# Values of a neighbourhood attention: two heads on two column halves of TensorE, one output copy and one reciprocal for two heads

## The chip, the cores and the metric

The kernel runs on the 8 cores of one Trainium2 chip. Each core computes 64 of the 512 output tokens and needs no other core. The metric is the device time of the slowest core in microseconds (us), as a median of several executions. Each core has the engines TensorE (PE; its weight loads are listed apart as PEld), VectorE (DVE), ScalarE (ACT), GpSimd (POOL) and SyncE (SP, which here only issues DMAs). They run side by side, each through its own list of instructions in order, and wait for one another by semaphores.

## The reference, cut to what matters

Two transformer blocks follow one another. The part that is changed is the neighbourhood attention of the second block: 16 heads of dimension 64, each query sees a window of 8 by 16 neighbours with a bias, and 256 context tokens besides, under one softmax:

```python
s_loc = einsum('bqhd,biqjhd->bhqij', q_row, k_win) * scale + bias
s_ctx = einsum('bqhd,bkhd->bhqk', q_row, k_ctx) * scale
p = softmax(concatenate([s_loc, s_ctx], axis=-1))
out = einsum('bhqij,biqjhd->bqhd', p_loc, v_win) + einsum('bhqk,bkhd->bqhd', p_ctx, v_ctx)
y = out.reshape(B, L, H * Dh) @ w_o
```

Before it stand the first block and the projections to q, k and v; behind it the product with `w_o`, a norm, a gated feed-forward with a convolution, and the output. All in float32.

## The kernel before, in words

Each core holds 80 queries (8 rows of 10 columns) and 512 keys: 256 tokens of the grid, masked by the bias table `tab`, and 256 context tokens. The 16 heads go through the attention as 8 pairs, since two heads of 64 features fill the 128 partitions.

For one head the steps are: scores (line 2003, TensorE: 80 queries by 512 keys into a PSUM bank); bias and negated maximum (1478, VectorE, in place in PSUM, maximum into `na_nmax`); the exponential (950, ScalarE, into `sc`, with the row sum into `na_den`); the reciprocal of the sum (1484) and the division (1486, VectorE, in place in `sc`); four turns of 80 by 128 (2013, TensorE), so that the keys come onto the partitions; the copy to `pn` (959, ScalarE). For a pair: the values (2025, TensorE), whose weights are 128 columns of `nv`, the two heads' values, and whose moving side is `pn` with both heads' 80 queries side by side, 160 columns, summed over four chunks of 128 keys; and the copy of the output to `no` (966, ScalarE). The values' product gives each head's values with each head's probabilities, and of the four quarters two are wanted: head 0's on partitions 0 to 63 and columns 0 to 79, head 1's on partitions 64 to 127 and columns 80 to 159. So there are two copies a pair. In the trace each float32 product counts as two passes, each with its own weight load.

The order of the instructions is written out by hand, engine by engine, with semaphores between them. TensorE goes pair by pair: turns of pair p, scores of pair p + 2, values of pair p. VectorE: for each pair both divisions, then both maxima of the next pair. ScalarE: the copies to `pn` of pair p, the output copies of pair p − 1, the exponentials of pair p + 2. The semaphores of the steps that are spoken of are `ns_ps` (scores are there), `ns_max`, `ns_exp` (exponential and sum are there), `ns_rden`, `ns_norm`, `np_ps`, `np_sb` (`pn` is there), `no_ps` and `no_sb` (`no` is there). The first two pairs have their scores, maxima, exponentials and divisions beside a large product (`na_v(3)`) on TensorE. At the end of the attention the output projection (lines 2038, 2060 and 1646) is taken in between: its first part waits for the sixth pair's output copy, and the values of the last two pairs stand between its parts. Behind it come the feed-forward's products (1646, 2089, 2097, 2130).

SP's queue loads the weights; some loads wait for steps of the attention (`ns_max`, `ns_ps`, `no_ps`), whose buffers they take over.

Of the kernel before, what the change touches and what calls it, by code (L numbers as in the profile page):

```python
# [22 lines left out]
ACT = mybir.ActivationFunctionType  # L23
# [4 lines left out]
P = 128  # L28
# [8 lines left out]
T1, TH, T2 = GRID_H * COLS, GRID_H * (COLS + HALO), GRID_H * QUERY_COLS  # L37
# [3 lines left out]
NA_HEADS, NA_DIM, WIN_H, WIN_W = 16, 64, 8, 16  # L41
# [123 lines left out]
def program(nc, t, out):  # L165
    ctx = ExitStack()
    with ctx:
        def place(name, at, shape, dt=F32):
            return nc.alloc_sbuf_tensor_at(name, shape, dt, offset=16512 + 4 * at)

        def sem(name):
            return ctx.enter_context(nc.semaphore(name))
# [25 lines left out]
        na_nmax, na_den, na_rden = small[:, 18:22], small[:, 22:26], small[:, 26:30]  # L198
# [104 lines left out]
        nv = place("nv", G + 16384, [P, 4, D])  # L303
# [8 lines left out]
        pn = [place("pn0", G + 4096, [P, 4, 2, T2]), place("pn1", G + 2048, [P, 4, 2, T2])]  # L312
        no = place("no", G + 2816, [P, KT, T2])
# [23 lines left out]
        def bank(n, cols=512):  # L337
            return ps[:, n, 0:cols]
# [5 lines left out]
        def rows(x, width=COLS):  # L344
            return x.rearrange("p (r c) -> p r c", c=width)

        def main(x):

            return x[:, HALO * GRID_H:]
# [18 lines left out]
        def landed(n):  # L368
# [35 lines left out]
        ns_ps, ns_max, ns_exp, ns_rden, ns_norm, np_ps, np_sb, no_ps, no_sb = (sem(n) for n in (  # L404
            "ns_ps", "ns_max", "ns_exp", "ns_rden", "ns_norm", "np_ps", "np_sb", "no_ps", "no_sb"))
# [23 lines left out]
        def slot(name, i):  # L429

            return GROUP[name, i] % 2

        def tiles(name, i, cols, per_bank):

            s = slot(name, i)
            return two(2 * s, cols) if per_bank == 2 else ps[:, 2 * s:2 * s + 2, 0:cols]

        def token_tiles(name, i):

            s = slot(name, i)  # L440
            return ps[:, 2 * s:2 * s + 2, :].rearrange("p b (q n) -> p (b q) n", q=2)
# [20 lines left out]

        def na_out_bank(p):

            return bank(4 if p == NA_HEADS // 2 - 1 else 2 * slot("na_o", 0) if p % 2 else 7, 2 * T2)

        returned = slice(FIRST_OUT - FIRST_QUERY, FIRST_OUT - FIRST_QUERY + OUT_COLS)
        halo = slice(returned.start - 1, returned.stop + 1, OUT_COLS + 1)
# [124 lines left out]
        def _(act):  # L593
# [79 lines left out]
            for i in range(2):  # L673
                act.wait_ge(*done("v", i))
                for c in range(SB_CHUNKS):
                    last = act.activation(v[:, c, 256 * i:256 * i + 256], token_tiles("v", i)[:, c, :], ACT.Copy, scale=v_rstd[:, c:c + 1])
# [36 lines left out]
            for p in range(SB_HEADS // 2):  # L713
                a, b, f = 2 * p, 2 * p + 1, 4 * p
# [246 lines left out]

            def na_out(p):
                act.wait_ge(no_ps, p + 1)
                for m in range(2):
                    half = slice(64 * m, 64 * m + 64)
                    last = act.activation(no[half, p, :], na_out_bank(p)[half, T2 * m:T2 * m + T2], ACT.Copy)
                last.then_inc(no_sb, 1)

            for h in range(4):
                na_exp(h)  # L970
# [1 line left out]
            for p in range(NA_HEADS // 2):  # L972
                na_probs(2 * p)
                na_probs(2 * p + 1)
                if p:
                    na_out(p - 1)
                if 2 * p + 4 < NA_HEADS:
                    na_exp(2 * p + 4)
                    na_exp(2 * p + 5)
            na_out(NA_HEADS // 2 - 1)  # L980


# [73 lines left out]
        def _(dve):  # L1056
            v_ = nc.vector
# [178 lines left out]
            for i in range(4):  # L1236
                dve.wait_ge(*done("mix", i))
                for m in range(2):
                    k = 2 * i + m
                    last = v_.tensor_tensor(xT[:, k, :], main(x1[:, k, :]), tiles("mix", i, T1, 2)[:, m, :], ALU.add)  # L1240
# [99 lines left out]
            for i in range(FT):  # L1340
                b = i % 2
# [138 lines left out]

            def na_norm(h):
                b = h % 4
                dve.wait_ge(ns_exp, h + 1)
                v_.reciprocal(na_rden[0:T2, b:b + 1], na_den[0:T2, b:b + 1]).then_inc(ns_rden, 1)
                dve.wait_ge(ns_rden, h + 1)
                v_.tensor_scalar(sc[:, b, :], sc[:, b, :], na_rden[0:T2, b:b + 1], None, ALU.mult).then_inc(ns_norm, 1)

            na_max(0)
# [1 line left out]
            for p in range(NA_HEADS // 2):  # L1490
                na_norm(2 * p)
                na_norm(2 * p + 1)
                if 2 * p + 2 < NA_HEADS:
                    na_max(2 * p + 2)
                    na_max(2 * p + 3)

            dve.wait_ge(xr_done, KT)
            for i in range(4):
                dve.wait_ge(*done("na_o", i))
                for m in range(2):  # L1500
                    k = 2 * i + m
                    last = v_.scalar_tensor_tensor(xr[:, k, :], tiles("na_o", i, T2, 2)[:, m, :], modv[:, 2 * KT + k:2 * KT + k + 1], xr[:, k, :],
                                                   ALU.mult, ALU.add)
# [68 lines left out]
            for p in OUT_ORDER:  # L1572
# [5 lines left out]
                for k in (2 * p, 2 * p + 1):  # L1578
                    c = k % 4
                    last = v_.scalar_tensor_tensor(rows(y[:, k, :], OUT_COLS),  # L1580
                                                   rows(ps[:, 4 + c // 2, P * c + TOUT * (k // 4):P * c + TOUT * (k // 4) + TOUT], OUT_COLS),
                                                   modv[:, 5 * KT + k:5 * KT + k + 1], rows(xr[:, k, :], QUERY_COLS)[:, :, returned],
                                                   ALU.mult, ALU.add)
# [4 lines left out]
        def _(pe):  # L1588
            mm = nc.tensor.matmul

            def product(o, w_h, w_l, x_h, x_l, first, last, **kw):

                mm(o, w_h, x_h, start=first, stop=False, **kw)  # L1593
                mm(o, w_h, x_l, start=False, stop=False, **kw)  # L1594
                return mm(o, w_l, x_h, start=False, stop=last, **kw)  # L1595
# [220 lines left out]
            for i in range(4):  # L1816
                w_h, w_l = weights("branch", i)
                for b, (x_h, x_l) in ((1, (yb_hi, yb_lo)), (0, (oa_hi, oa_lo))):
# [3 lines left out]
                    for m in range(2):  # L1822
                        o = bank(2 * slot("branch", i) + m)
                        for k in range(4):
                            w = slice(256 * (4 * b + k) + P * m, 256 * (4 * b + k) + P * m + P)
                            last = product(o[:, T1 * b:T1 * b + T1], w_h[:, w], w_l[:, w], x_h[:, k, :], x_l[:, k, :],
                                           b == 1 and k == 0, k == 3, skip_group_check=True)
# [83 lines left out]
            for j, (p, g) in enumerate(DOWN):  # L1911
# [3 lines left out]
                for k in range(lo, hi):  # L1915
                    if p == 0:
                        pe.wait_ge(a_l, k + 1)
                    for m in range(2):
                        w = slice(256 * (k - lo) + P * m, 256 * (k - lo) + P * m + P)
                        last = product(o[m], w_h[:, w], w_l[:, w], a_hi[:, k, :], a_lo[:, k, :], k == 0 and m == 0, k == FT - 1,  # L1920
                                       skip_group_check=True)
# [95 lines left out]
            def na_values(p):  # L2017
                pe.wait_ge(np_sb, 2 * p + 2)

                pe.wait_ge(nv_done, p // 2 + 1)  # L2020
                if p >= 2:

                    pe.wait_ge(no_sb, p - 1)
                for c in range(4):
                    last = mm(na_out_bank(p), nv[:, c, P * p:P * p + P], pn[p % 2][:, c, :, :].rearrange("p a n -> p (a n)"),  # L2025
                              start=c == 0, stop=c == 3, skip_group_check=True)
                last.then_inc(no_ps, 1)

            na_scores(0)
# [12 lines left out]
            for p in range(NA_HEADS // 2):  # L2042
                na_transpose(2 * p)
                if p == 0:
                    na_scores(2)
                na_transpose(2 * p + 1)
                if p and 2 * p + 4 < NA_HEADS:
                    na_scores(p + 2)
                elif p:

                    first_na_o(range(4) if p == NA_HEADS // 2 - 2 else range(4, 6))
                na_values(p)
# [103 lines left out]
            for c in range(4):  # L2156
# [3 lines left out]
                last = nc.tensor.transpose(ps[:, 4 + c // 2, P * c:P * c + P], yt[:, P * c:P * c + P], ident)  # L2160
# [129 lines left out]
```

## Time and profile before

| | |
|---|---|
| time, median of 3 runs | 781.89 us (780.7 to 782.34) |
| the profiled execution's own time | 781.05 us |
| its span on the slowest core (core 3) | 779.0 us; the other cores 771.1 (core 1) to 776.5 |
| TensorE busy | 758.1 us, 97% of the span |
| VectorE, ScalarE, GpSimd busy | 64%, 48%, 16% |
| chain that ended last | TensorE 74%, DMA 12%, GpSimd 4%, issue 4%, VectorE 3%, ScalarE 3% |

The page gives busy times and the chain that ended last: from the last instruction back to what released it, step by step. The span runs from the first to the last instruction of a core; the time of an execution contains a little more. TensorE's busy time is an average over stages. In the neighbourhood attention, between about 656 and 688 us on core 3, TensorE, VectorE and ScalarE wait for one another, and that stage is read from the timeline, with the start and length of each instruction and what ended the idle time before it. The granted clock of TensorE is listed for any stretch as a share of full speed; 1.00 is 2.4 GHz and 0.50 is 1.2 GHz.

### The profile page before, as it was taken

What the parts mean: (1) busy time and instruction counts of PE and PEld (TensorE: products, weight loads), DVE (VectorE), ACT (ScalarE), POOL (GpSimd) and SP (SyncE); (2) the same over time, 40 slices, a digit from 0 to 9 for tenths busy, and PEclk for the clock granted to TensorE, in tenths of its full rate; (3) what the DMA queues carried; (4) which work ended last, traced back from release to release, by engine and by line L of the source; (5) the groups of instructions that cost most, each with busy time, mean ns of one, the idle gap of its engine ahead of it and who ended that gap; (6) DMA issues with size and microseconds to landing.
All of it is one profiled execution on the core that took longest, in us unless ns stands there. A gap on an engine that the chain in (4) does not pass through costs nothing.

```text
span 779.0 us, 14130 instructions; the slowest of 8 cores (771.1 to 779.0 us)
## 1 busy us (share of the span) xinstructions
PE 758.1 (97%) x5898; PEld 690.9 (89%) x5898; DVE 497.2 (64%) x786; ACT 370.5 (48%) x596; POOL 127.6 (16%) x116
## 2 busy tenths in 40 slices
PE   6999999999999999999999999999999999999997
PEld 5899999999999999999999999999988997794344
DVE  3674867645767575686887777887665564624553
ACT  4766356456854634555445445455523224624330
POOL 0000000000812000022554552113621100000000
PEclk8999999999999999999999999999999999999999
DMA  8934344345356665447777768876268859999980
GB/s 211 333 117 162 109 148 146 138 143 183 129 193 189 234 233 186 151 158 252 260 259 212 250 207 266 272 249 223 69 212 262 281 192 305 352 323 332 339 295 15
DMA packets 28671, 167.35 MB, mean 215 GB/s; under 512 B 3184, under 2 KB 3824, under 8 KB 12528
## 3 DMA queue, kind: packets, MB, share of 16 engines
q1 hardware_dynamic: 20160, 135.41, 52.1%
q10 hardware_dynamic: 4896, 16.62, 6.7%
q0 software_dynamic: 3552, 14.42, 5.9%
q8 instruction: 46, 0.75, 0.4%
q14 instruction: 17, 0.14, 0.1%
HBM read 166.18 MB, written 0.26 MB: 214 GB/s over the span
## 4 chain that ended last, share of the span: by engine, by line
PE 74%; DMA 12%; POOL 4%; issue 4%; DVE 3%; ACT 3%; ACTq 0%; DVEq 0%; POOLq 0%
PE ps L1593 18%; PE ps L1595 18%; PE ps L1594 18%; DMA own_w<-w_mod 6%; PE ps L2089 5%; PE ps L2130 2%; DMA cb<-cb 2%; PE ps L1646 2%; POOL tab L583 2%; DMA tab<-rpb 1%; PE ps L2025 1%; PE ps L2097 1%; POOL hm_lo L554 1%; DVE own_junk L1452 1%; DMA vec<-vec 1%
## 5 line engine op out<-in xcount | busy, mean ns | idle before, releaser
L1061 DVE TENSOR_TENSOR w_lo<-w_raw,w_hi 128x2048 fp32r<-128x2048 f32 (+3 forms) x90 | 197.7, 2196 | 99.3 <-ACT w_hi L608 90.2
L608 ACT ACTIVATE w_hi<-w_raw 128x2048 fp32r<-128x2048 f32 (+1 forms) x84 | 158.5, 1888 | 66.0 <-PE ps L1595 53.6
L1593 PE MATMUL ps<-xf_hi,w_hi 128*128 128x256 f32 x352 | 99.8, 284 | 0.4 <-DVE ft L1346 0.4
L1594 PE MATMUL ps<-xf_lo,w_hi 128*128 128x256 f32 x352 | 99.4, 282 | 0.0
L1595 PE MATMUL ps<-xf_hi,w_lo 128*128 128x256 f32 x352 | 98.8, 281 | 0.0
L1593 PE MATMUL ps<-xg_hi,w_hi 128*128 128x256 f32 (+1 forms) x256 | 72.9, 285 | 0.0
L1595 PE MATMUL ps<-xg_hi,w_lo 128*128 128x256 f32 (+1 forms) x256 | 72.3, 283 | 0.0
L1594 PE MATMUL ps<-xg_lo,w_hi 128*128 128x256 f32 (+1 forms) x256 | 72.2, 282 | 0.0
L1595 PEld LDWEIGHTS ps<-xf_hi,w_lo 128*128 128x128 f32 x352 | 66.8, 190 | 0.0
L1593 PEld LDWEIGHTS ps<-xf_hi,w_hi 128*128 128x128 f32 x352 | 65.9, 187 | 0.6 <-issue 0.6
L568 POOL TENSOR_TENSOR a_lo<-ff,a_hi 128x256 fp32r<-128x256 f32 x22 | 55.4, 2518 | 66.9 <-ACT a_hi L873 66.9
L1594 PEld LDWEIGHTS ps<-xf_lo,w_hi 128*128 128x128 f32 x352 | 66.2, 188 | 0.0
L1593 PE MATMUL ps<-a_hi,w_hi 128*128 128x256 f32 x176 | 49.9, 284 | 0.0
L1595 PE MATMUL ps<-a_hi,w_lo 128*128 128x256 f32 x176 | 49.8, 283 | 0.0
L1594 PE MATMUL ps<-a_lo,w_hi 128*128 128x256 f32 x176 | 49.4, 280 | 0.0
L1593 PEld LDWEIGHTS ps<-xg_hi,w_hi 128*128 128x128 f32 x256 | 48.2, 188 | 0.0
L1595 PEld LDWEIGHTS ps<-xg_hi,w_lo 128*128 128x128 f32 x256 | 48.2, 188 | 0.0
L1594 PEld LDWEIGHTS ps<-xg_lo,w_hi 128*128 128x128 f32 x256 | 48.2, 188 | 0.0
L1452 DVE CUSTOM_DVE_ANT_0 own_junk<-own_w,cb 128x1024 bf16<-128x1024 f32 x21 | 25.7, 1223 | 28.5 <-DMA own_w<-w_mod 28.4
L1260 DVE CUSTOM_DVE_ANT_0 mod_junk<-wm,cb 128x1024 bf16<-128x1024 f32 x32 | 40.5, 1266 | 0.4
L870 ACT ACTIVATE fs<-ft 128x256 f32<-128x256 f32 x22 | 9.2, 419 | 60.2 <-DVE ft L1346 60.2
L2089 PE MATMUL ps<-w_raw,hs_own 128*64 128x512 f32 x160 | 36.3, 598 | 0.0
(355 smaller groups left out, 2056.8 us busy)
## 6 DMA issues: line engine op xcount, KB each, us to landing
w_raw<-w SPq DMA_DIRECT2D x121, 1024.0 KB, 7.0
wm<-w_mod ACTq DMA_DIRECT2D x27, 512.0 KB, 5.4
own_w<-w_mod POOLq DMA_DIRECT2D x21, 512.0 KB, 6.6
w_raw<-w SPq DMA_DIRECT2D x4, 768.0 KB, 6.2
xall<-xall ACTq DMA_DIRECT2D x5, 256.0 KB, 12.3
tab<-rpb POOLq DMA_DIRECT2D x1, 1280.0 KB, 11.0
cst<-cst SPq DMA_DIRECT2D x1, 1092.0 KB, 16.6
x<-x SPq DMA_DIRECT2D x1, 1088.0 KB, 19.9
```

The lines of the kernel that those rows point to most:

```text
L568: pool.tensor_tensor(a_lo[:, i, :], ff[:, i % 2, :], a_hi[:, i, :].bitcast(F32), ALU.subtract).then_inc(a_l, 1)
L583: pool.tensor_tensor(tab[:, h, :], cst[0:T2, C_WIN:C_WIN + T1], tab[:, h, :], ALU.subtract).then_inc(tab_done, 1)
L608: act.activation(whi[j % SPLIT_SLOTS][:, 0:cols], raw[SLOT[n]][:, 0:cols], ACT.Copy).then_inc(w_hi, 1)
L1061: return v_.tensor_tensor(to, full, high.bitcast(F32), ALU.subtract)
L1260: v_.tensor_tensor_reduce(out=(mod_junk if j < MOD_FIRST else down_junk)[:, :], in0=wm[:, b % 2, :], in1=cb[vector][:, :], scale=1.0, scal ...
L1452: v_.tensor_tensor_reduce(out=own_junk[:, :], in0=own_w[m % OWN_RING][:, :], in1=cb[0][:, :], scale=1.0, scalar=0.0, op0=ALU.mult, op1=ALU ...
L1593: mm(o, w_h, x_h, start=first, stop=False, **kw)
L1594: mm(o, w_h, x_l, start=False, stop=False, **kw)
L1595: return mm(o, w_l, x_h, start=False, stop=last, **kw)
L1646: last = mm(o[:, m, :], w[:, 256 * k + P * m:256 * k + P * m + P], x[:, k, :], start=k == 0 and m == 0, stop=k == KT - 1, skip_group_check ...
L2089: last = mm(ps[64 * part:64 * part + 64, ag_bank(b), :], hs_own[:, k, :], wide_weights(b, part, k), start=k == 0, stop=k == KT - 1, skip_g ...
L2130: last_down[0] = mm(ps[64 * half:64 * half + 64, 2 * col, 0:256], fn[:, k, :], w[:, at:at + 256], start=k == 0, stop=k == FT - 1, skip_gro ...
```

## The change

Three edits in the attention:

- The values of a pair become eight products in place of four. For each chunk of keys, head 0 takes 64 columns of `nv` as weights and its own 80 columns of `pn`, with the output on partitions 0 to 63 (the left column half of the array); head 1 takes the other 64 columns and its own `pn`, with the output on partitions 64 to 127 (the right half). Both write the same 80 columns of one bank, and no quarter is computed that isn't wanted.
- So the output of a pair lies in one block of 128 partitions by 80 columns, and one copy takes it to `no` in place of two.
- The reciprocal is taken once for the two heads of a pair. It waits for the sums of both (`ns_exp` of the odd head), and both divisions follow it.

```diff
@@ -462,7 +462,7 @@
 
         def na_out_bank(p):
 
-            return bank(4 if p == NA_HEADS // 2 - 1 else 2 * slot("na_o", 0) if p % 2 else 7, 2 * T2)
+            return bank(4 if p == NA_HEADS // 2 - 1 else 2 * slot("na_o", 0) if p % 2 else 7, T2)
 
         returned = slice(FIRST_OUT - FIRST_QUERY, FIRST_OUT - FIRST_QUERY + OUT_COLS)
         halo = slice(returned.start - 1, returned.stop + 1, OUT_COLS + 1)
@@ -961,10 +961,7 @@
 
             def na_out(p):
                 act.wait_ge(no_ps, p + 1)
-                for m in range(2):
-                    half = slice(64 * m, 64 * m + 64)
-                    last = act.activation(no[half, p, :], na_out_bank(p)[half, T2 * m:T2 * m + T2], ACT.Copy)
-                last.then_inc(no_sb, 1)
+                act.activation(no[:, p, :], na_out_bank(p), ACT.Copy).then_inc(no_sb, 1)
 
             for h in range(4):
                 na_exp(h)
@@ -1480,9 +1477,10 @@
 
             def na_norm(h):
                 b = h % 4
-                dve.wait_ge(ns_exp, h + 1)
-                v_.reciprocal(na_rden[0:T2, b:b + 1], na_den[0:T2, b:b + 1]).then_inc(ns_rden, 1)
-                dve.wait_ge(ns_rden, h + 1)
+                if h % 2 == 0:
+                    dve.wait_ge(ns_exp, h + 2)
+                    v_.reciprocal(na_rden[0:T2, b:b + 2], na_den[0:T2, b:b + 2]).then_inc(ns_rden, 1)
+                    dve.wait_ge(ns_rden, h // 2 + 1)
                 v_.tensor_scalar(sc[:, b, :], sc[:, b, :], na_rden[0:T2, b:b + 1], None, ALU.mult).then_inc(ns_norm, 1)
 
             na_max(0)
@@ -2022,8 +2020,9 @@
 
                     pe.wait_ge(no_sb, p - 1)
                 for c in range(4):
-                    last = mm(na_out_bank(p), nv[:, c, P * p:P * p + P], pn[p % 2][:, c, :, :].rearrange("p a n -> p (a n)"),
-                              start=c == 0, stop=c == 3, skip_group_check=True)
+                    for m in range(2):
+                        last = mm(na_out_bank(p)[64 * m:64 * m + 64, :], nv[:, c, P * p + 64 * m:P * p + 64 * m + 64], pn[p % 2][:, c, m, :],
+                                  start=c == 0, stop=c == 3, skip_group_check=True)
                 last.then_inc(no_ps, 1)
 
             na_scores(0)
```

VectorE, in the middle of the attention (the maxima's second half is listed as an instruction of its own with 80x1). Before, from the end of a pair's maxima to the next pair's:

```order
L1478 ISA ps,small<-ps,tab 80x512 [waits tab_done,ns_ps]
L1478 ISA small 80x1
L1484 RECIPROCAL small<-small 80x1 [waits ns_exp]
L1486 TENSOR_SCALAR sc<-sc,small 80x512 [waits ns_rden]
L1484 RECIPROCAL small<-small 80x1 [waits ns_exp]
L1486 TENSOR_SCALAR sc<-sc,small 80x512 [waits ns_rden]
L1478 ISA ps,small<-ps,tab 80x512 [waits ns_exp,tab_done,ns_ps]
L1478 ISA small 80x1
L1478 ISA ps,small<-ps,tab 80x512 [waits ns_exp,tab_done,ns_ps]
L1478 ISA small 80x1
L1484 RECIPROCAL small<-small 80x1 [waits ns_exp]
```

and with the change:

```order
L1475 ISA small 80x1
L1482 RECIPROCAL small<-small 80x2 [waits ns_exp]
L1484 TENSOR_SCALAR sc<-sc,small 80x512 [waits ns_rden]
L1484 TENSOR_SCALAR sc<-sc,small 80x512
L1475 ISA ps,small<-ps,tab 80x512 [waits ns_exp,tab_done,ns_ps]
L1475 ISA small 80x1
L1475 ISA ps,small<-ps,tab 80x512 [waits ns_exp,tab_done,ns_ps]
L1475 ISA small 80x1
L1482 RECIPROCAL small<-small 80x2 [waits ns_exp]
```

Two waits for `ns_exp`, each ahead of one head's division, became one ahead of both; the line numbers are 2 or 3 lower.

TensorE, the turns of a pair, the scores two pairs on, the values, and the next pair's turns. Before:

```order
L2013 MATMUL ps<-cst,sc 128x80 [waits np_sb,ns_norm]
L2013 MATMUL ps<-cst,sc 128x80 x3
L2013 MATMUL ps<-cst,sc 128x80 [waits np_sb,ns_norm]
L2013 MATMUL ps<-cst,sc 128x80 x3
L2003 MATMUL ps<-nkT,nqT 80x512 [waits ns_exp]
L2003 MATMUL ps<-nkT,nqT 80x512
L2025 MATMUL ps<-pn_180,nv 128x160 [waits no_sb,nv_done,np_sb]
L2025 MATMUL ps<-pn_180,nv 128x160 x3
L2013 MATMUL ps<-cst,sc 128x80 [waits np_sb,ns_norm]
L2013 MATMUL ps<-cst,sc 128x80 x3
```

and with the change:

```order
L2011 MATMUL ps<-cst,sc 128x80 [waits np_sb,ns_norm]
L2011 MATMUL ps<-cst,sc 128x80 x3
L2011 MATMUL ps<-cst,sc 128x80 [waits np_sb,ns_norm]
L2011 MATMUL ps<-cst,sc 128x80 x3
L2001 MATMUL ps<-nkT,nqT 80x512 [waits ns_exp]
L2001 MATMUL ps<-nkT,nqT 80x512
L2024 MATMUL ps<-pn_180,nv 64x80 [waits no_sb,nv_done,np_sb]
L2024 MATMUL ps<-pn_180,nv 64x80 x7
L2011 MATMUL ps<-cst,sc 128x80 [waits np_sb,ns_norm]
L2011 MATMUL ps<-cst,sc 128x80 x3
```

The values' four products of 128 output partitions by 160 columns became eight of 64 by 80 at the same place; nothing else moved. On ScalarE the two copies of 64x80 behind the copies to `pn` became one of 128x80.

## Rows read from the trace of the kernel before

**Rows 1.** the page's first line
```profile
span 779.0 us, 14130 instructions; the slowest of 8 cores (771.1 to 779.0 us)
```

**Rows 2.** chain of waits: start us, us, engine, line, instructions; attention and output products
```profile
664.70 1.35 PE ps L2025 x8
...
688.69 10.79 PE ps L1646 x96
...
758.09 15.69 PE ps L2130 x144
```

**Rows 3.** timeline, VectorE and ScalarE: start us, us, instruction, [idle before it <- releaser]
```profile
661.77 0.69 DVE L1478 CUSTOM_DVE_ANT_1 ps<-ps,tab 80x512 f32<-80x512 f32 x1 [0.94 <-PE ps L2003]
...
662.56 0.69 ACT L950 ACTIVATE sc<-ps,small 80x512 f32<-80x512 f32 x1 [0.96 <-DVE small L1478]
...
663.36 0.16 DVE L1484 RECIPROCAL small<-small 80x1 f32<-80x1 f32 x1 [0.19 <-ACT sc L950]
...
663.56 0.48 DVE L1486 TENSOR_SCALAR sc<-sc,small 80x512 f32<-80x512 f32 x1
663.80 0.19 ACT L950 ACTIVATION_READ_ACCUMULATOR sc<-ps,small 80x1 f32 x1
...
664.03 0.16 DVE L1484 RECIPROCAL small<-small 80x1 f32<-80x1 f32 x1
664.22 0.48 DVE L1486 TENSOR_SCALAR sc<-sc,small 80x512 f32<-80x512 f32 x1
...
664.63 0.70 DVE L1478 CUSTOM_DVE_ANT_1 ps<-ps,tab 80x512 f32<-80x512 f32 x1
...
665.42 0.68 ACT L950 ACTIVATE sc<-ps,small 80x512 f32<-80x512 f32 x1 [0.41 <-DVE small L1478]
...
674.33 0.69 ACT L950 ACTIVATE sc<-ps,small 80x512 f32<-80x512 f32 x1 [0.58 <-DVE small L1478]
```

**Rows 4.** timeline, TensorE (PEld: weight loads), one lap; last row from a later lap
```profile
661.67 1.11 PEld L2025 LDWEIGHTS ps<-pn,nv 128*128 128x128 f32 x8 [0.80 <-ACT pn L959]
...
662.72 0.69 PEld L2013 LDWEIGHTS ps<-cst,sc 80*128 80x128 f32 x8
662.86 0.72 PE L2013 MATMUL ps<-cst,sc 80*128 80x80 f32 x8
...
663.51 0.22 PEld L2003 LDWEIGHTS ps<-nkT,nqT 64*80 64x80 f32 x4
...
665.07 0.98 PE L2025 MATMUL ps<-pn,nv 128*128 128x160 f32 x6
```

**Rows 5.** instructions by line, core 3: ns min/median/max, first and last start us
```profile
L2025 PEld LDWEIGHTS ps<-pn,nv x64: 186/190/338, 658.8 to 683.8; 128*128 128x128 f32 x64
L2025 PE MATMUL ps<-pn,nv x64: 299/299/474, 658.8 to 684.0; 128*128 128x160 f32 x64
...
L2130 PEld LDWEIGHTS ps<-w_raw,fn x176: 132/137/137, 753.2 to 773.2; 128*64 128x64 f32 x176
```

**Rows 6.** timeline, the restart of TensorE behind the laps
```profile
676.31 0.47 ACT L966 ACTIVATE no<-ps 64x80 f32<-64x80 f32 x2
...
676.92 1.98 PE L2038 MATMUL ps<-no,w_raw 128*128 128x80 f32 x16 [1.57 <-ACT no L966]
```

**Rows 7.** instructions by line, core 1 (two rows), then core 3
```profile
L950 ACT ACTIVATE sc<-ps,small x16: 671/678/687, 638.5 to 668.7; 80x512 f32<-80x512 f32 x16
...
L2025 PE MATMUL ps<-pn,nv x64: 299/299/403, 652.5 to 676.0; 128*128 128x160 f32 x64
...
L950 ACT ACTIVATE sc<-ps,small x16: 670/679/687, 644.8 to 675.0; 80x512 f32<-80x512 f32 x16
```

**Rows 8.** stretches, core 3: length, each engine's busy time, PEclk, DMA share, GB/s
```profile
269.50:276.00 6.50, 5.16 (x37) 4.75 (x37) 6.50 (x9) 2.34 (x3) 0.00 (x0) 1.00 0.61 193
675.30:676.90 1.60, 0.06 (x1) 0.01 (x1) 1.11 (x3) 1.47 (x6) 0.00 (x0) 1.00 0.98 333
679.00:682.40 3.40, 3.40 (x20) 3.36 (x18) 0.00 (x0) 0.85 (x3) 0.00 (x0) 0.50 1.00 417
```

## The prediction

> **What bounds the kernel now.** I read the page first, then the chain of waits backwards from the end, then the timeline of the neighbourhood attention on the slowest core (core 3). The span is 779.0 us there and 771.1 on core 1, the fastest [rows 1]; the profiled execution took 781.05 us, so 2.05 us lie outside the span. The median of the three runs shown is 781.89, 0.84 above this execution. After the attention the chain is TensorE alone, line after line [rows 2]. The length of what follows is the same on a fast and on the slow core: from the last product of the attention's values (line 2025) to the end is 779.0 − 684.0 = 95.0 us on core 3 and 771.1 − 676.0 = 95.1 us on core 1 [rows 1, 5, 7]. So a microsecond won or lost in the attention reaches the end whole, and the question is only when TensorE finishes the attention. Up to its third head pair the pairs wait for other work (weights, the values of the last unit), so the change starts to count there.
>
> In the attention each head pair is one lap. VectorE adds the bias and takes the maximum (1478), ScalarE takes the exponentials (950), VectorE divides (1484, 1486) and then does the maxima of the next pair, which free the next exponentials [rows 3]. One lap of this ring, from the even head's exponential at 662.56 to the next pair's at 665.42, is 2.86 us. Beside it runs TensorE's lap: values 661.67 to 662.86, turns to 663.51, scores to 664.70 [rows 2, 4]. The chain of waits goes through the values at 664.70. At 661.77 the maximum had waited 0.94 for TensorE's scores; where that occurs a lap is longer than the ring's 2.86. From the exponentials of pair 3 (662.56) to those of pair 7 (674.33) are 11.77 us for four laps, 2.94 each [rows 3].
>
> **The change part by part.**
>
> The reciprocal for two heads removes 8 of 16 instructions, but it may start only when the odd head's sum is read. Now the even head's reciprocal starts at 663.36, while ScalarE is still in the odd head's exponential, whose sum is read by 663.80 + 0.19 = 663.99; the odd one starts right behind that, at 664.03 [rows 3]. With the change the one reciprocal starts at 664.03, the even division 0.20 after it (663.56 − 663.36) at 664.23, the odd one 0.41 later (664.63 − 664.22, the distance of a division to what follows it) at 664.64. That is where the maximum of the next pair starts today; it now starts at 665.04. Behind the waiting reciprocal stand both divisions and both maxima, and the exponentials wait for those. The lap grows by one division, 0.41, to 3.27 us. The removed reciprocals give nothing back, since they lay beside the odd exponential. Four laps at 3.27 are 13.08 us against 11.77: **+1.31 us**. For pairs 0 and 1 the wait costs nothing, since VectorE then waits for TensorE's scores; nor for pair 2's divisions, as VectorE idled 0.94 before the maximum at 661.77 [rows 3].
>
> The values: now 8 passes of 160 columns a pair, 0.136 us apart ((0.98 − 0.30)/5) [rows 4, 5], 1.09 us. Then 16 passes of 80 columns, in column halves. No row has this form. The nearest is the output product of line 2130, also 64 columns of weights in two halves: 15.69/144 = 0.109 a pass of 256 columns [rows 2], so by columns 0.034 for 80, and 16 of them 0.55 us. The other end is the spacing of 80-column passes with full-width weights, 10.79/96 = 0.112 [rows 2]: 16 of them take 1.79. I take 0.55, since that row has the same halves and the same weight width, and since its 64-column loads are shorter (137 against 190 ns) [rows 5]. A further cost: the array changes its tile form between values and turns, which it does not now. Loads of the turns begin 0.06 before those of the values end (661.67 + 1.11 against 662.72), those of the scores, a change of form, 0.10 after the turns' (662.72 + 0.69 against 663.51) [rows 4]. The difference, 0.16, is the price of a change of form; I take 0.15.
>
> Within the four laps this is hidden: TensorE's lap falls to about 2.86 − 0.54 + 0.15 = 2.47 and the ring needs 3.27. It counts at two places. Pair 3's maximum waits for TensorE's scores today, so this first lap gains 0.54 − 0.15: **−0.39 us**. Behind pair 7 TensorE alone runs to the end, and the values of the last two pairs stand between full-width products, with two changes of form each: 2 × (0.54 − 0.30): **−0.48 us**.
>
> The output copy: two copies of 64 partitions take 0.47, one of 128 takes as long as one of them, about 0.23. In the laps ScalarE idles before its exponentials, so it is worth nothing there. Once it counts: TensorE's restart at 676.92 waits for the copy begun at 676.31 [rows 6]: **−0.24 us**. The order of DMAs, SP's queue and PSUM's banks stay as they are.
>
> The sum is 1.31 − 0.39 − 0.48 − 0.24 = **+0.20 us**: 781.25 against the execution's 781.05. Against the median shown that is 782.1.
>
> One rule speaks against the halves. Line 2130's passes lie 0.109 apart, so that the two halves together take 0.218 for 256 columns; 256 columns at two clocks each are 0.213 at 2.4 GHz, and the weight loads leave next to no mark [rows 2]. The Trainium skill (TensorE: Matmul & The Clock Gate, Part 3, The mechanism) says that a weight load overlaps a running matmul only where the row groups differ, and column halves share theirs. By that rule load and stream of 80 columns would add up, and the sum would be that of rival 2, +1.5; the trace disagrees with it for line 2130.
>
> **The rivals.**
>
> 1. Clock. On core 3 TensorE idles from 675.30 to 676.90, and from 679.0 to 682.4 its granted clock is 0.50, 1.2 GHz [rows 8]. Core 3 needs 9.0 us from its last exponential (675.0) to its last value product (684.0), core 1 without such a stretch 7.3 (668.7 to 676.0) [rows 5, 7]: a stretch costs 1.7 us on the path. With the change TensorE idles more: 3.27 − 2.47 = 0.8 in each lap, and before the restart about 2.1 in place of 1.6 (the copy ends 0.24 sooner behind the last exponentials, the turns before it 0.8 sooner, the slack of a lap). The rival is one more such stretch on the core that ends last, on the side of slower: +0.20 + 1.7 = +1.9, 784.0. It decides as soon as the idle of a lap counts beside that of the restart. Against it: after some 1.3 us of idle within 269.5 to 276.0 the clock stayed at 1.00 [rows 8], and in the laps TensorE would still work for three quarters of the time.
>
> 2. The halves save nothing: loads and streams of a pair follow one another. The 53 ns by which a full-width load is longer (190 − 137) are 64 columns' worth [rows 5]; with 0.068 for the stream that is 0.121 a pair of passes, eight of them 0.97, a gain of 0.12 for 0.54. First lap +0.03, last two values +0.36: 1.31 + 0.03 + 0.36 − 0.24 = +1.5, 783.4. This is where the rule above leads. At the far end, 1.79 for the values, TensorE's lap is 2.86 + 0.70 + 0.15 = 3.71 and bounds the stage: 0.85 + 4 × (3.71 − 2.94) + 2 × 1.00 − 0.24 = +5.7, 787.6.
>
> 3. The waiting reciprocal costs nothing, because the ring is not what sets the lap. Then laps fall to the 2.86 of the ring today: 4 × (2.86 − 2.94) − 0.39 − 0.48 − 0.24 = −1.4, 780.5. For it: some laps are set by TensorE's scores. Against it: the maximum at 664.63 starts with no idle behind the division, so any delay of the division is one of the maximum.
>
> 4. The stretch at 1.2 GHz that core 3 has now falls away, as on core 1: +0.20 − 1.7 = −1.5, 780.4. More idle speaks against it.
>
> **How the numbers follow.** Forecast (+0.2) 0.52; one more slow stretch 0.19; halves save nothing 0.11; the far end 0.03; the wait is free 0.09; a slow stretch less 0.06. What a measurement of this kernel can tell from no change is about 0.2%, 1.6 us. The runs shown spread over 1.6 us themselves. Slower than that: most of the first rival (0.16), half of the second (0.06), the far end (0.03) and 0.02 of the forecast's own spread, 0.27. Faster: 0.03 of the third, 0.04 of the fourth, 0.03 from the forecast's spread, 0.10. Within it: 0.63. The range runs from 780.4, which holds the cases of gain, to 784.5, which holds another slow stretch and the halves that save nothing; the far end is left out. The forecast's own range is 781.3 to 782.9.
>
> **What would show it.** Right: the exponentials of successive pairs 3.27 apart from pair 3 to 7; VectorE's reciprocal eight times, each with an idle in front released by ScalarE's second sum; TensorE waiting some 0.8 a lap; the first passes of a pair's values in two halves a few ns apart and about 0.55 in all; one copy of 0.23. Wrong: laps still under 3.0 (rival 3), values of 0.9 or more (rival 2), rows of granted clock 0.50 in the laps or twice in the last part (rival 1). The forecast falls if the time is below 780.4 or above 784.5.

## The result and the profile after

The changed kernel takes 802.41 us, the median of four executions (800.93 to 803.86), against 782.12 before in the same comparison: 1.026 times as long, 95% interval 1.0234 to 1.0285. The forecast was 782.1 with a range to 784.5. It was wrong, and by far: 20 us of loss where 0.2 were expected. All eight cores need long: their spans are 791.1 to 798.8 us. Times here and below are medians of all executions of a kernel unless another is named, while the ratios leave out executions in which a whole die ran at a lower clock; where too few are left, no ratio is given.

The page of the changed kernel, slowest core (core 0): the span, TensorE's granted clock in 40 slices of 20 us (in tenths of full speed), and the chain that ended last.

```profile
span 798.8 us, 14242 instructions; the slowest of 8 cores (791.1 to 798.8 us)
...
PEclk8999999999999999999999999999999999558999
...
PE 75%; DMA 11%; DVE 4%; issue 4%; POOL 4%; ACT 2%; ACTq 0%; DVEq 0%; POOLq 0%
```

The chain still is TensorE, as before. What is new stands in the clock: two slices at 5 and one at 8, about 679 to 739 us. Before, the whole row is 9 behind the first slice.

The laps themselves came out nearly as worked out. Timeline of core 0, one lap (start us, us, engine, line, instruction, idle before it and its releaser), to be read beside [rows 3, 4]:

```profile
664.23 0.68 ACT L950 ACTIVATE sc<-ps,small 80x512 f32<-80x512 f32 x1 [1.04 <-DVE small L1475]
...
665.47 0.19 ACT L950 ACTIVATION_READ_ACCUMULATOR sc<-ps,small 80x1 f32 x1
...
665.70 0.16 DVE L1482 RECIPROCAL small<-small 80x2 f32<-80x2 f32 x1 [0.86 <-ACT sc L950]
665.89 0.88 DVE L1484 TENSOR_SCALAR sc<-sc,small 80x512 f32<-80x512 f32 x2
666.20 0.24 ACT L964 ACTIVATE no<-ps 128x80 f32<-128x80 f32 x1
666.36 0.61 PEld L2024 LDWEIGHTS ps<-pn,nv 128*64 128x64 f32 x16 [1.62 <-ACT pn L959]
666.37 0.77 PE L2024 MATMUL ps<-pn,nv 128*64 128x80 f32 x16 [0.75 <-ACT pn L959]
666.69 0.69 DVE L1475 CUSTOM_DVE_ANT_1 ps<-ps,tab 80x512 f32<-80x512 f32 x1
667.07 0.61 PEld L2011 LDWEIGHTS ps<-cst,sc 80*128 80x128 f32 x8
...
667.47 0.68 ACT L950 ACTIVATE sc<-ps,small 80x512 f32<-80x512 f32 x1 [1.04 <-DVE small L1475]
```

The one reciprocal starts at 665.70, right behind the second sum (665.47 + 0.19), with 0.86 of idle in front; two divisions, the maximum at 666.69, the next exponentials at 667.47, 3.24 behind the last ones. The values begin at 666.37 after 0.75 us of idle, and the turns' loads at 667.07: 16 passes and the change of form in 0.70. The copy takes 0.24.

The loss is behind the laps. TensorE's restart on core 0, from pair 7's first exponential on, to be read beside [rows 6]:

```profile
673.96 0.68 ACT L950 ACTIVATE sc<-ps,small 80x512 f32<-80x512 f32 x1 [1.04 <-DVE small L1475]
...
675.94 0.23 ACT L964 ACTIVATE no<-ps 128x80 f32<-128x80 f32 x1
...
676.32 0.87 PE L2037 MATMUL ps<-no,w_raw 128*128 128x80 f32 x6 [1.98 <-ACT no L964]
```

Stretches of core 0 (length, busy time of each engine and instructions, TensorE's clock, DMA share, GB/s), to be read beside [rows 8]:

```profile
674.30:676.30 2.00, 0.04 (x1) 0.01 (x1) 1.11 (x5) 1.87 (x7) 0.00 (x0) 1.00 0.93 315
...
681.50:721.00 39.50, 39.50 (x197) 39.19 (x195) 8.70 (x41) 8.53 (x32) 0.00 (x0) 0.50 0.62 226
721.00:724.80 3.80, 3.80 (x12) 1.17 (x13) 1.87 (x9) 1.06 (x3) 0.00 (x0) 0.50 0.64 231
724.80:740.00 15.20, 15.20 (x86) 5.23 (x82) 3.09 (x14) 2.89 (x12) 0.00 (x0) 1.00 0.56 176
```

TensorE idles 2 us, and shortly after it has resumed the clock is at 0.50, 1.2 GHz. Before, that lasted 3.4 us on core 3. Here it lasts from 677.1 to 724.9, 47.8 us, with TensorE busy throughout, and it ends some 3.7 us after the products of line 2088 have begun (2.0 to 4.7 on the eight cores). Every core shows it, 44.4 to 51.2 us long. The work in the stretch, by line (ns min/median/max, first and last start):

```profile
L2037 PE MATMUL ps<-no,w_raw x32: 275/421/422, 676.3 to 691.4; 128*128 128x80 f32 x32
...
L1644 PE MATMUL ps<-no,w_raw x64: 421/421/421, 693.3 to 706.7; 128*128 128x80 f32 x64
...
L1644 PE MATMUL ps<-hf,w_raw x64: 421/421/426, 706.9 to 720.8; 128*128 128x82 f32 x64
...
L2088 PE MATMUL ps<-w_raw,hs_own x160: 592/592/1112, 721.2 to 770.6; 128*64 128x512 f32 x160
```

Nearly all of it is products of 80 or 82 columns, each with a load of 128 columns of weights (line 2059 too); a pass took 275 ns before and takes 421 here, at 1.2 GHz, and the 64 of the first row of line 1644 start 0.213 us apart ((706.7 − 693.3)/63), where 0.112 was read before. Among them lie the values of the last two pairs in halves, 32 passes of 80 columns. The wide products behind them have 512 columns.

Where the 20 us are: from the start of pair 7's exponentials to the first wide product core 0 now needs 47.2 us, against 28.9 on core 3 before (27.2 on a core without a stretch). The rest to the end takes 77.7 in place of 75.8, the tail of the stretch.

### The profile page after: what moved, and what is told of

The parts are those of the page before. It is cut to its first block, busy times and chain, and to the rows that moved or that the text cites. A ratio compares the mean times of both kernels' runs of the same rounds, so it can differ in the third digit from the quotient of the medians.

```text
span 798.8 us, 14242 instructions; the slowest of 8 cores (791.1 to 798.8 us)
## 1 busy us (share of the span) xinstructions
PE 773.7 (97%) x5962; PEld 704.1 (88%) x5962; DVE 495.2 (62%) x778; ACT 368.7 (46%) x588; POOL 126.6 (16%) x116
## 3 DMA queue, kind: packets, MB, share of 16 engines
q1 hardware_dynamic: 20160, 135.41, 51.2%
## 4 chain that ended last, share of the span: by engine, by line
PE 75%; DMA 11%; DVE 4%; issue 4%; POOL 4%; ACT 2%; ACTq 0%; DVEq 0%; POOLq 0%
PE ps L1591 18%; PE ps L1592 17%; PE ps L1593 17%; PE ps L2088 5%; DMA own_w<-w_mod 4%; PE ps L1644 4%; PE ps L2129 2%; DMA cb<-cb 2%; DMA xall<-xall 2%; POOL tab L583 2%; DMA tab<-rpb 1%; PE ps L2096 1%; DMA memT<-memT 1%; POOL hm_lo L554 1%; ACT w_hi L608 1%
## 5 line engine op out<-in xcount | busy, mean ns | idle before, releaser
L2088 PE MATMUL ps<-w_raw,hs_own 128*64 128x512 f32 x160 | 38.2, 623 | 0.0
```

What stands on the lines that cost most here:

```text
L2088: last = mm(ps[64 * part:64 * part + 64, ag_bank(b), :], hs_own[:, k, :], wide_weights(b, part, k), start=k == 0, stop=k == KT - 1, skip_g ...
```

## The experiments

Two theories at first. A: the longer idle that the shared reciprocal brings costs, since the clock now falls everywhere and the work behind can't raise it. B: the clock falls as it did before, and what raised it again after 3.4 us were the values at 160 columns, which the change took away. B has forms that are told apart later; B1, where the expectations number them, is the one by which the work that lies inside the stretch decides.

**A reciprocal per head again, halves and one copy kept.**

```diff
-                if h % 2 == 0:
-                    dve.wait_ge(ns_exp, h + 2)
-                    v_.reciprocal(na_rden[0:T2, b:b + 2], na_den[0:T2, b:b + 2]).then_inc(ns_rden, 1)
-                    dve.wait_ge(ns_rden, h // 2 + 1)
+                dve.wait_ge(ns_exp, h + 1)
+                v_.reciprocal(na_rden[0:T2, b:b + 1], na_den[0:T2, b:b + 1]).then_inc(ns_rden, 1)
+                dve.wait_ge(ns_rden, h + 1)
```

> The changed kernel with a reciprocal per head again; halves and one copy stay. Theory A (the longer idle that the shared reciprocal brings is what costs: the clock falls on every core and the work behind cannot raise it): laps back to 2.9 us, at most the short stretches at half clock of the kernel before, about 781. Theory B (the narrow values cost: the clock falls on some cores as before, and what raised it again after 3.4 us was the 160-column values): stretches of some 44 us at half clock on the cores that fall, 5 of 8 or so, and the slowest core near 798 to 802.

Measured: 799.56 us, ratio 1.024 (1.0216 to 1.0265). Spans and mean clock of two cores, then stretches of core 4:

```profile
core 3: 774.9 us, clock 0.990
core 4: 797.5 us, clock 0.964
```

```profile
675.10:676.60 1.50, 0.00 (x0) 0.00 (x0) 1.27 (x4) 1.43 (x5) 0.00 (x0) 1.00 1.09 350
678.60:722.80 44.20, 44.20 (x225) 42.12 (x226) 10.23 (x48) 9.46 (x34) 0.00 (x0) 0.50 0.67 244
```

The laps are back at 2.85 (11.40 us for four), shorter than before, and TensorE's idle is 1.59 us, what it was before (1.57). Yet the stretch at 0.50 lasts 44 us and more on seven of eight cores. Core 3, whose clock did not fall, ends at 774.9. So neither the shared reciprocal nor a longer idle is needed for the loss: A falls.

**Only the shared reciprocal, on the kernel before.** The edit is the one above, the other way round.

> The kernel before with only the reciprocal shared; values at 160 columns, two copies. Both theories: laps of 3.27 us, some 1.3 us more up to the last exponentials. Theory A: half clock on all cores for 44 us or so, about 800. Theory B: half clock on most cores, but over after 3.4 or 6.8 us, so 783 to 786.

Measured: 782.87 us, ratio 1.0027 (1.0016 to 1.0037). Stretches of core 3, and its timeline of TensorE in the second of them:

```profile
675.80:677.60 1.80, 0.03 (x1) 0.01 (x1) 1.04 (x3) 1.67 (x7) 0.00 (x0) 1.00 0.98 309
677.80:684.60 6.80, 6.80 (x35) 6.76 (x34) 0.00 (x0) 0.63 (x2) 0.00 (x0) 0.50 1.02 416
684.60:720.00 35.40, 35.40 (x265) 26.11 (x266) 11.17 (x53) 11.78 (x46) 0.00 (x0) 1.00 0.89 297
```

```profile
677.62 3.47 PE L2039 MATMUL ps<-no,w_raw 128*128 128x80 f32 x16 [1.79 <-ACT no L966]
680.88 2.42 PE L2026 MATMUL ps<-pn,nv 128*128 128x160 f32 x8
```

Here the clock fell on all eight cores, after 1.79 us of idle, and rose again after 3.4 us on seven and 6.8 on this one. Inside lie the 160-column values, from 680.88. This is what the shared reciprocal costs alone: 0.27%, from laps of 3.25 and a short stretch on every core, and 0.1 us below the range that was expected with B. B holds.

**The idle filled.** Four products of 512 columns between the turns and the first output product of the changed kernel.

```diff
+                    if p == NA_HEADS // 2 - 2:
+                        filler_products(4)   # mm(bank(5), ident, nkT[:, 0, :], start=True, stop=True)
                     first_na_o(range(4) if p == NA_HEADS // 2 - 2 else range(4, 6))
```

> The changed kernel with four products of 512 columns (about 1.7 us, into an unused bank, no result used) between the turns of pair 6 and the first output product, where TensorE waits 1.98 us. Both theories need the idle there for the fall: the granted clock stays 1.00 through the output products, the time falls by some 18 to 20 us to about 782 to 784. If the laps' own idle (0.75 each) is enough for the fall, the long stretch stays and the time is 800 or more.

Measured: 781.51 us, ratio 1.0002 (0.9987 to 1.0018). Core 0, the filled time and what follows:

```profile
674.90:676.90 2.00, 2.00 (x26) 1.62 (x27) 1.70 (x5) 0.96 (x4) 0.00 (x0) 1.00 0.83 311
...
679.70:720.00 40.30, 40.30 (x323) 29.42 (x323) 12.81 (x59) 12.20 (x46) 0.00 (x0) 1.00 0.99 340
```

No core's clock fell there, and the whole loss is gone, though the laps still have 0.75 us of idle each and the fill outlasts the idle by 1.3 us. The fall needs the idle ahead of the output products, not that of the laps.

**Wide products in the middle of the stretch.** Six products of 512 columns some 5 us behind the last values of the changed kernel, with output products ahead of them and behind.

```diff
             pe.wait_ge(ns_exp, NA_HEADS)
             second_na_o(range(6))
+            filler_products(6)
```

> The changed kernel with six products of 512 columns (no result used) behind the values of the last pair, in the middle of the long stretch at half clock. If the clock stays low only because the 80-column products behind do not raise it, it rises within or shortly after these six (5.1 us at half clock) and stays at 1.00: the stretch is some 15 to 17 us long in place of 44, the time about 788 to 792. If something else holds it down, the six add 5 us: about 807.

Measured: 793.92 us, ratio 1.0163 (1.0143 to 1.0183). Core 4, the stretch and what follows, and the timeline of TensorE at its end:

```profile
676.00:693.00 17.00, 16.15 (x91) 14.52 (x92) 1.00 (x3) 1.94 (x7) 0.00 (x0) 0.50 0.89 346
693.00:720.00 27.00, 27.00 (x187) 20.39 (x187) 10.40 (x49) 8.52 (x31) 0.00 (x0) 1.00 0.63 232
```

```profile
691.15 3.25 PE L2033 MATMUL ps<-nkT,cst 128*128 128x512 f32 x5
```

The six begin at 691.15 (the row shows the first five of their twelve passes), and the clock is at 1.00 from 693.0 on. It stays there, through the same 80-column products that did not raise it. The stretch is 17 us on six cores and 13.7 on two. So what lies behind keeps the clock once it is up, and did not bring it up within 44 us in the changed kernel. The time is 2 us above the range that was expected.

**Only pairs 6 and 7 at 160 columns, on the changed kernel.** Their two copies come back with it.

```diff
                 for c in range(4):
+                    if p >= 6:
+                        last = mm(na_out_bank(p), nv[:, c, P * p:P * p + P], pn[p % 2][:, c, :, :].rearrange("p a n -> p (a n)"), ...)
+                        continue
                     for m in range(2):
```

> The changed kernel with the values of the last two pairs (6 and 7) at 160 columns and two copies, as before; halves in pairs 0 to 5. Theory B1 (the values behind the idle decide: those two pairs raise the clock again): half clock on most cores, over after 3.4 us; laps of 3.25; about 782 to 784. Theory B2 (the narrow values in the laps have lowered what TensorE shows as its work, and that holds the clock down): long stretches, about 800.

Measured: 782.39 us, ratio 1.0002 (0.9978 to 1.0027). Core 4:

```profile
680.30:683.70 3.40, 3.40 (x16) 3.36 (x16) 0.00 (x0) 0.00 (x0) 0.00 (x0) 0.50 1.01 422
683.70:720.00 36.30, 36.30 (x277) 26.85 (x277) 11.35 (x53) 12.29 (x47) 0.00 (x0) 1.00 0.92 322
```

The clock falls on all eight cores and is up again after 3.4 us on two and 6.8 on six. Two pairs' values out of eight take away the whole loss, and they are the two that lie inside the stretch: B1.

**Only pairs 6 and 7 in halves, on the kernel before.** The same edit the other way round, with one copy for these pairs.

> The kernel before (a reciprocal per head, laps at 160 columns) with only the values of pairs 6 and 7 in halves. B1: long stretches of some 44 us on the cores whose clock falls, about 800. B2: as before, 781 to 783.

Measured: 799.8 us in the profiled execution. Core 1:

```profile
674.00:675.50 1.50, 0.00 (x0) 0.03 (x1) 1.03 (x3) 1.35 (x6) 0.00 (x0) 1.00 1.22 333
676.80:724.60 47.80, 47.80 (x237) 43.83 (x237) 10.57 (x49) 9.82 (x35) 0.00 (x0) 0.50 0.68 248
```

Four cores fell, and all four stay at 0.50 for 44 us or more; the four others end at 769.0 to 776.7. B1 again, from the other side.

**Full width, but 80 columns.** What of the halves is it, the half array or the short products? The kernel before, with the values of pairs 6 and 7 in two products of 80 columns over the full 128 weight columns.

```diff
+                    if p >= 6:
+                        for m in range(2):
+                            last = mm(na_out_bank(p)[:, T2 * m:T2 * m + T2], nv[:, c, P * p:P * p + P], pn[p % 2][:, c, m, :], ...)
+                        continue
```

> The kernel before, with the values of pairs 6 and 7 as two products of 80 columns each over the full 128 weight columns in place of one of 160; the output as before, so the same columns in all at full width, with twice the weight loads. If half the array's width is what leaves the clock down, the clock rises again after 3.4 or 6.8 us as before, and only the 16 passes at 0.112 us cost: 1.4 us for two pairs, about 783 to 785. If short products, each with a weight load longer than its stream, leave it down, the stretches last some 44 us on the cores that fall and the time is about 800.

Measured: 802.58 us (five executions, 799.36 to 804.51), against 782.08 before. Core 3, stretches and the timeline of TensorE at the beginning of the second:

```profile
672.80:674.40 1.60, 0.03 (x1) 0.03 (x1) 1.11 (x3) 1.45 (x6) 0.00 (x0) 1.00 0.99 333
675.50:726.70 51.20, 51.20 (x236) 48.42 (x237) 10.56 (x49) 10.25 (x37) 0.00 (x0) 0.50 0.65 221
```

```profile
674.40 2.64 PE L2043 MATMUL ps<-no,w_raw 128*128 128x80 f32 x16 [1.57 <-ACT no L966]
676.83 3.62 PE L2027 MATMUL ps<-pn,nv 128*128 128x80 f32 x16
```

Four cores fell, each for 47.8 or 51.2 us. The array is used at full width here, and the columns are as many in all. Short products are enough; half the width is not needed, and neither is the single copy, as this kernel keeps two. Nor does half the width keep the clock down: the products of line 2088 of the changed kernel have 64 columns of weights and 512 moving columns, and on all 23 cores with a long stretch, in the four kernels that have it, it ends 1.4 to 4.7 us after these begin. Half-width products of 160 columns were not tried.

**A version that beats both.** If the first output product doesn't write the bank that the sixth pair's output is read from, its first part can fill the idle. VectorE reads the other bank to match.

```diff
-                o = tiles("na_o", 0, T2, 2)
+                o = two(5, T2)
                 for k in ks:
-                    pe.wait_ge(no_sb, max(k + 1, 6))
+                    pe.wait_ge(no_sb, k + 1)
```

On the kernel before:

> The kernel before with the first output product's accumulator in another bank, so that its first part need not wait for the sixth pair's output copy and fills TensorE's 1.57 us of idle. No half clock behind it; the first output product starts some 1.6 us sooner and the 1.7 us of a short stretch go: about 778.5 (1.7 on a core without a stretch, 3.3 on one with).

Measured: 778.56 us, ratio 0.9958 (0.9934 to 0.9983); no clock fell there. With halves, one copy, and a reciprocal per head:

> Halves and one copy, a reciprocal per head, and the same early start of the first output product. If the fall needs the idle there: no half clock, laps of 2.85, about 777 (0.8 sooner at the last exponentials, 1.5 at the restart, 0.8 in the values, and 1.7 for the stretch that goes). If the laps' idle suffices for a fall, long stretches and about 795.

Measured: 778.08 us, ratio 0.995 (0.9909 to 0.999). Its slowest core:

```profile
span 777.7 us, 14250 instructions; the slowest of 8 cores (766.4 to 777.7 us)
...
677.00:680.00 3.00, 3.00 (x41) 2.83 (x38) 2.10 (x8) 2.21 (x7) 0.00 (x0) 1.00 1.01 355
680.00:702.00 22.00, 22.00 (x218) 21.65 (x216) 6.61 (x33) 6.35 (x23) 0.00 (x0) 1.00 1.00 339
```

TensorE works through without a pause and the clock stays at 1.00 on all cores at this place. What fills the idle here has 80 columns, not 512, so it is the idle that brings the fall. From pair 2's exponentials to the end every core takes 115.4 us (116.9 without the halves; before, 118.7 on a core without a stretch, 120.4 with one of 3.4 us). The two ratios can't be told apart, but within each core's trace the halves and the one copy are worth 1.6 us once the clock is safe. The ratio stands for 3.9 us with an interval from 0.8 to 7.1, and so can't be told from the 5.0 of the traces (120.4 − 115.4).

## Why the prediction was wrong

The terms that the sum has came out nearly as worked out. Four laps took 12.99 us against 11.77, +1.22 (said +1.31). The first lap went from 3.89 to 3.45, −0.44 (said −0.39). TensorE's restart comes 2.35 after pair 7's exponentials in place of 2.59, −0.24 as said. Two passes of the values, one in each half, start 6 ns apart, and the next two 0.069 later (said 0.068); a change of form showed as 0.15. What the last two values give back is seen in the first experiment on core 3, whose clock stayed up: from the restart to the first wide product 24.12 against 24.63, −0.51 (said −0.48). These make about 0.0 where +0.2 stood. The sentence of the Trainium skill (TensorE: Matmul & The Clock Gate, Part 3, The mechanism) that a load overlaps a running product only in another row group is not what this trace shows: the two halves take the same rows, their 64-column loads lie in each pair of passes, and a pair takes the 0.069 of its stream; the section's other condition, a load into the background weight buffer, stays open here.

What failed is a premise of the sum, and with it the price of the first rival. The premise is in the first paragraph: that the 95.0 us behind the last value product are the same whatever happens ahead. So the sum has no term for the stretch at 1.2 GHz behind the restart and leaves it on the slowest core as it was, 3.4 us. The 95 us were alike on core 1 and core 3 because both ran them at full clock. The changed kernel's core 0 takes 114.4.

The first rival did look at the clock. It had the place right, and that more idle ahead of the restart goes with more falls: 24 of 24 cores after 1.98 to 1.99 us of idle in three kernels, 8 of 8 after 1.79 in one, 20 of 32 after 1.56 to 1.59 in four, 0 of 24 where the idle was filled. But it reckoned with one stretch more, and none came: core 3 had one before and has one now, and it lasts 44.4 us in place of 3.4. It made the idle of the laps a condition, and with the idle of the restart filled the 0.75 us of each lap brought no fall. And its price of 1.7 us was mis-sized: in the first experiment, from pair 2's exponentials to the end, the seven cores with a long stretch take 138.1 to 139.7 us and core 3 takes 117.2, so a stretch costs 21 to 23. The 1.7 was read from stretches of the kernel before, in which the 160-column values of pairs 6 and 7 lie; the change replaces just these. So I priced the fall with the recovery of the old work and did not ask what the clock would rise on with the new.

None of the chances stood for what came. The 0.19 was for a further stretch; that the stretch which five of eight cores already had would last longer was given none. Rivals 2, 3 and 4 did not occur: the values gain what was said, the ring does set the lap, and the slow stretch did not fall away.

What stays open: why cores with the same 1.6 us of idle differ in whether they fall, and what else than the columns of a product tells the 160-column values from the 80-column ones. The runs show which work lay in the stretch when the clock rose; no more is claimed.

## What to carry to other kernels

A wait on TensorE that lies on the path costs its own length and, if the granted clock falls behind it, whatever the work after it needs to bring the clock up. Before making products shorter, look in the trace at the places where the clock falls and which products run when it rises again: shortening these can cost far more than they take (here the last two pairs' values gave back 0.5 us and the stretch took some 20). The cure was cheap: let work that is already there fill the wait.

Sharing one small instruction between two steps of a pipeline is a wait for the later one. Here it removed instructions of 0.16 us that lay beside other work, and lengthened each lap by 0.4, from 2.85 to 3.25.

## What the runs showed that was not expected

The clock need not come back while TensorE is busy: 39.5 us without a gap left it at 0.50 on core 0 of the changed kernel, and the 80-column products that left it there kept it at 1.00 when they came to it so (23.9 us on core 3 of the first experiment, and behind the six wide products). Whether the clock fell at a wait of 1.6 us thus decided over some 21 us: within one execution of the first experiment core 3 ended at 774.9 and core 4 at 797.5.
